# Hybrid decoder layer: first-bias products of two column chunks issued together on the two row halves

## The edit

In chunks 0 and 2 of an expert, two bias matmuls of 64 rows each now open the sums of this chunk and the next one, in two PSUM banks; the bias matmul at the end of each chunk is gone. For that the ones stand in rows 0 to 2 and 64 to 66, each half of a bias is loaded by two DMAs (one per row half), the hidden chunks use banks 0, 1, 0, 7, and the transposed gated values use bank 6 alone. The chunk waits once, at its start, for the later of its two granules. The increment of `granule_used` for the second granule moves to the first transpose behind the chunk; the wait for `at_lo` moves from `outputs` to `turn`, one step later.

```diff
--- before.py
+++ after.py
@@ -553,6 +553,8 @@
         h2_rows = h2_d.rearrange("(t p) d -> p t d", p=P)
 
 
+        HIDDEN_BANK = (0, 1, 0, 7)
+
         def hidden_granule(s):
 
             return 2 * s if s < 3 else 3 * s - 2
@@ -1711,7 +1713,7 @@
             def turn_hi(n, c):
 
                 act.wait_ge(at_psum, n + 1)
-                nc.scalar.activation(u_hi[:, c % 2, 0:256], bank[:, 6 + c % 2, 0:256], ACT.Copy, scale=1 / 1.702)\
+                nc.scalar.activation(u_hi[:, c % 2, 0:256], bank[:, 6, 0:256], ACT.Copy, scale=1 / 1.702)\
                     .then_inc(at_hi, 1)
 
             def rows_hi(n):
@@ -1721,7 +1723,10 @@
 
             def bias_half(n, e, half):
 
-                act.dma_start(bias1[half][0:3], bias_d[e, :, 1024 * half:1024 * half + 1024]).then_inc(bias1_in[half], 16)
+                for step in range(2):
+                    first = 1024 * half + 512 * step
+                    act.dma_start(bias1[half][64 * step:64 * step + 3, 0:512], bias_d[e, :, first:first + 512])\
+                        .then_inc(bias1_in[half], 16)
 
             def run(passes):
                 base = passes * STEPS
@@ -1800,7 +1805,8 @@
             link = Tally(dve, dve_own)
             mixer_dve(dve, link)
             link(nc.vector.memset(one3, 0.0))
-            nc.vector.memset(one3[0:3], 1.0).then_inc(one3_set, 1)
+            nc.vector.memset(one3[0:3], 1.0)
+            nc.vector.memset(one3[64:67], 1.0).then_inc(one3_set, 1)
 
             dve.wait_ge(sq_done, TT)
             nc.vector.tensor_scalar(ss, ss, 1.0 / D, EPS, ALU.mult, ALU.add).then_inc(rms_ready, 1)
@@ -1910,7 +1916,7 @@
 
             def gate(n, c, between=None):
 
-                hid = bank[:, c % 2].rearrange("p (n two) -> p two n", two=2)
+                hid = bank[:, HIDDEN_BANK[c]].rearrange("p (n two) -> p two n", two=2)
                 dve.wait_ge(h_done, n + 1)
                 nc.vector.tensor_scalar(glu, hid[:, 0], 7.0, None, ALU.min).then_inc(glu_ready, 1)
                 nc.vector.tensor_scalar(lin, hid[:, 1], 7.0, -7.0, ALU.min, ALU.max).then_inc(lin_ready, 1)
@@ -1923,7 +1929,7 @@
 
             def turn_lo(n, c):
                 dve.wait_ge(at_hi, n + 1)
-                nc.vector.scalar_tensor_tensor(out=u_lo[:, c % 2, 0:256], in0=bank[:, 6 + c % 2, 0:256], scalar=1 / 1.702,
+                nc.vector.scalar_tensor_tensor(out=u_lo[:, c % 2, 0:256], in0=bank[:, 6, 0:256], scalar=1 / 1.702,
                                                in1=u_hi[:, c % 2, 0:256].bitcast(F32), op0=ALU.mult, op1=ALU.subtract)\
                     .then_inc(at_lo, 1)
 
@@ -1964,7 +1970,7 @@
                     if last and c == 3:
                         split_lo(dve, g[0])
                     else:
-                        gate(n + 1, (c + 1) % 2, g[0])
+                        gate(n + 1, (c + 1) % 4, g[0])
                     for granule in g[1:]:
                         split_lo(dve, granule)
                     if not (last and c == 3):
@@ -2050,36 +2056,40 @@
                     m = nc.tensor.transpose(bank[:, 4 + k // 4, (k % 4) * P:(k % 4 + 1) * P], xg[:, k], ident)
                 m.then_inc(xt_psum, 1)
 
-            def hidden(g0, g1, c, n, expert):
-
-                hid = bank[:, c % 2]
-                if not (isinstance(n, int) and n < 2):
-                    pe.wait_ge(act_ready, n - 1)
+            def hidden(g0, g1, c, n, expert, step_before=False):
+
+                if c % 2 == 0:
+                    if not (isinstance(n, int) and n < 2):
+                        pe.wait_ge(act_ready, n - 1)
+                    pe.wait_ge(bias1_in[c // 2], expert * 32 + 32)
+                    for step in range(2):
+                        rows_b = slice(64 * step, 64 * step + 64)
+                        nc.tensor.matmul(bank[:, HIDDEN_BANK[c + step]], one3[rows_b], bias1[c // 2][rows_b, 0:512],
+                                         start=True, stop=False)
+                pe.wait_ge(lo_done, g1.n + 1)
                 for k in range(KD):
                     g = (g0, g1)[k // 4]
-                    if k % 4 == 0:
-                        pe.wait_ge(lo_done, g.n + 1)
                     cols = slice(512 * (k % 4), 512 * (k % 4) + 512)
                     rows_k = slice(k * P % 512, k * P % 512 + P)
-                    m = product(hid, t_hi[:, k // 4, rows_k], t_lo[:, k // 4, rows_k], whi[:, g.slot, cols],
-                                wlo[:, g.slot, cols], k == 0, False)
-                    if k % 4 == 3:
+                    m = product(bank[:, HIDDEN_BANK[c]], t_hi[:, k // 4, rows_k], t_lo[:, k // 4, rows_k],
+                                whi[:, g.slot, cols], wlo[:, g.slot, cols], False, k == KD - 1)
+                    if k == 3 or k == 0 and step_before:
                         m.then_inc(granule_used, 1)
-                pe.wait_ge(bias1_in[c // 2], expert * 16 + 16)
-                nc.tensor.matmul(hid, one3, bias1[c // 2][:, 512 * (c % 2):512 * (c % 2) + 512],
-                                 start=False, stop=True).then_inc(h_done, 1)
-
-            def turn(n, c):
+                m.then_inc(h_done, 1)
+
+            def turn(n, c, ends_step):
                 pe.wait_ge(act_ready, n + 1)
-
-                for j in range(2):
-                    m = nc.tensor.transpose(bank[:, 6 + c % 2, j * P:(j + 1) * P], act_t[c % 2][:, j * P:(j + 1) * P],
-                                            ident)
-                m.then_inc(at_psum, 1)
-
-            def outputs(g, n, c, expert):
-
-                pe.wait_ge(at_lo, n + 1)
+                if not (isinstance(n, int) and n == 0):
+                    pe.wait_ge(at_lo, n)
+                m = nc.tensor.transpose(bank[:, 6, 0:P], act_t[c % 2][:, 0:P], ident)
+                if ends_step:
+                    m.then_inc(granule_used, 1)
+                nc.tensor.transpose(bank[:, 6, P:2 * P], act_t[c % 2][:, P:2 * P], ident).then_inc(at_psum, 1)
+
+            def outputs(g, n, c, expert, last):
+
+                if last and c == 3:
+                    pe.wait_ge(at_lo, n + 1)
                 if c == 0:
                     pe.wait_ge(y_copied, expert + 1)
                 pe.wait_ge(lo_done, g.n + 1)
@@ -2098,8 +2108,8 @@
                 pe.wait_ge(one3_set, 1)
                 pe.wait_ge(xt_lo, passes * NE + 1)
                 hidden(g[0], g[1], 0, base, passes * NE)
-                hidden(g[2], g[3], 1, base + 1, passes * NE)
-                turn(base, 0)
+                hidden(g[2], g[3], 1, base + 1, passes * NE, True)
+                turn(base, 0, True)
 
                 def body(e, c, last):
                     n = e * 4 + base + c
@@ -2114,8 +2124,8 @@
                             pe.wait_ge(xt_lo, expert + 2)
                         hidden(ga, gb, (c + 2) % 4, n + 2, expert if c < 2 else expert + 1)
                     if not (last and c == 3):
-                        turn(n + 1, (c + 1) % 2)
-                    outputs(step_granules(c, passes, e, last)[0], n, c, expert)
+                        turn(n + 1, (c + 1) % 2, not (last and c == 2))
+                    outputs(step_granules(c, passes, e, last)[0], n, c, expert, last)
 
                 expert_loop(pe, body, passes)
```

## What the kernel has to compute

```python
def expert_block(args):
    xb, e = args
    hid = xb @ w1[e] + b1[e]
    return clamped_swiglu(hid) @ w2[e] + b2[e]
...
def clamped_swiglu(hid):
    x_glu = jnp.minimum(hid[..., ::2], SWIGLU_LIMIT)
    x_lin = jnp.clip(hid[..., 1::2], -SWIGLU_LIMIT, SWIGLU_LIMIT)
    return x_glu * jax.nn.sigmoid(SWIGLU_ALPHA * x_glu) * (x_lin + 1.0)
```

## The kernel as it stood

| what | before |
|---|---|
| median of 3 runs | 2142.35 us (2139.36 to 2142.74) |
| profiled execution: its own time | 2143.4 us |
| profiled execution: its span | 2141.6 us |
| PE busy | 2050.1 us (96%) |
| DVE busy | 1567.5 us (73%) |
| ACT busy | 1263.1 us (59%) |
| chain that ended last, on PE | 86% |
| mean granted TensorE clock | 0.976 |

### Profiler output for the unedited kernel

One profiled execution on the slowest core, in us unless ns is written; L12 is line 12 of the kernel. 1 busy time (PEld: TensorE's weight loads), 2 busy tenths in 40 slices (PEclk: granted clock), 3 DMA queues, 4 the chain that ended last, 5 costly groups with the idle time before them and its releaser, 6 DMA issues.

```text
span 2141.6 us, 27147 instructions
## 1 busy us (share of the span) xinstructions
PE 2050.1 (96%) x9517; PEld 1635.8 (76%) x9517; DVE 1567.5 (73%) x1499; ACT 1263.1 (59%) x1316; POOL 327.9 (15%) x212
## 2 busy tenths in 40 slices
PE   7999999999999999869999999999999999999993
PEld 5888887777777778757787878787878787878772
DVE  4234335466756644359999999999999999999986
ACT  4344343355555542217777777777777777777772
POOL 0000000030321300001121212121212121212142
PEclk9999999999999999969999999999999999999996
DMA  6442222212220382529999999999999999999993
GB/s 230 168 157 80 78 85 93 99 60 86 72 79 15 126 292 79 179 92 342 370 371 363 362 370 371 369 358 369 360 372 366 365 369 361 376 367 371 366 390 137
DMA packets 241082, 530.85 MB, mean 248 GB/s; under 512 B 16679, under 2 KB 28255, under 8 KB 240960
## 3 DMA queue, kind: packets, MB, share of 16 engines
q1 hardware_dynamic: 227168, 498.19, 64.4%
q0 software_dynamic: 12944, 29.38, 3.7%
q10 hardware_dynamic: 912, 2.49, 0.3%
HBM read 508.61 MB, written 38.70 MB: 256 GB/s over the span
## 4 chain that ended last, share of the span: by engine, by line
PE 86%; DVE 7%; ACT 3%; DMA 2%; issue 2%; SPq 0%; POOL 0%; POOLq 0%; DVEq 0%; ACTq 0%
PE bank L604 25%; PE bank L606 24%; PE bank L605 24%; DVE arena L1067 1%; PE bank L1367 1%; PE bank L2050 1%; DVE wlo L591 1%; PE bank L2069 1%; PE bank L1478 1%; PE bank L2076 1%; PE bank L1505 1%; ACT whi L586 1%; DMA yt_d<-arena 1%; DMA t_plain<-in_w_dram 1%; PE bank L1353 1%
## 5 line engine op out<-in xcount | busy, mean ns | idle before, releaser
L591 DVE TENSOR_TENSOR wlo<-raw,whi 128x2048 fp32r<-128x2048 f32 x316 | 722.8, 2299 | 198.1 <-ACT whi L586 189.6
L586 ACT ACTIVATE whi<-raw 128x2048 fp32r<-128x2048 f32 x316 | 602.7, 1912 | 71.5 <-PE bank L606 57.4
L604 PE MATMUL bank<-whi,t_hi 128*128 128x512 f32 x1312 | 524.0, 399 | 5.7 <-issue 2.4
L605 PE MATMUL bank<-wlo,t_hi 128*128 128x512 f32 x1312 | 513.2, 391 | 0.0
L606 PE MATMUL bank<-whi,t_lo 128*128 128x512 f32 x1312 | 513.1, 391 | 0.0
L591 DVE TENSOR_TENSOR wlo<-t_plain,whi 128x2048 fp32r<-128x2048 f32 x128 | 292.8, 2289 | 57.6 <-ACT whi L586 57.6
L604 PEld LDWEIGHTS bank<-whi,t_hi 128*128 128x128 f32 x1312 | 255.3, 195 | 67.5 <-issue 16.9
L586 ACT ACTIVATE whi<-t_plain 128x2048 fp32r<-128x2048 f32 x128 | 245.6, 1920 | 97.1 <-PE bank L606 91.2
L606 PEld LDWEIGHTS bank<-whi,t_lo 128*128 128x128 f32 x1312 | 255.0, 194 | 49.8
L605 PEld LDWEIGHTS bank<-wlo,t_hi 128*128 128x128 f32 x1312 | 255.6, 195 | 47.5 <-issue 1.0
L604 PE MATMUL bank<-t_hi,whi 128*128 128x512 f32 x608 | 246.0, 405 | 1.9 <-DVE t_lo L972 1.3
(11 more groups left out here) (286 smaller groups left out, 2284.3 us busy)
## 6 DMA issues: line engine op xcount, KB each, us to landing
raw<-in_w_dram SPq DMA_DIRECT2D x256, 1024.0 KB, 6.7
t_plain<-in_w_dram SPq DMA_DIRECT2D x128, 1024.0 KB, 7.1
raw<-in_w_in_dram SPq DMA_DIRECT2D x42, 1024.0 KB, 5.3
y_d<-cst SPq DMA_DIRECT2D x4, 2048.0 KB, 11.4
raw<-in_w_branch_ssm_dram SPq DMA_DIRECT2D x8, 1024.0 KB, 12.7
raw<-in_w_in_dram SPq DMA_DIRECT2D x8, 512.0 KB, 5.3
yt_d<-arena SPq DMA_DIRECT2D x16, 256.0 KB, 2.4
arena<-yt_d SPq DMA_DIRECT2D x4, 1024.0 KB, 9.7
```

The source lines that it names most:

```text
L586: nc.scalar.activation(whi[:, g.slot], landing[g.raw], ACT.Copy).then_inc(hi_done, 1)
L591: nc.vector.tensor_tensor(wlo[:, g.slot], landing[g.raw], whi[:, g.slot].bitcast(F32), ALU.subtract).then_inc(lo_done, 1)
L604: nc.tensor.matmul(ps, a_hi, b_hi, start=start, stop=False)
L605: nc.tensor.matmul(ps, a_hi, b_lo, start=False, stop=False)
```

## On the chip

About level: a run takes 0.29% more time than it did.

The changed kernel takes 2147.85 us (median of 11 runs, 2143.98 to 2151.96) against 2141.72 us before (11 runs, 2138.54 to 2145.16). The ratio is 1.0029, 95% interval 1.0021 to 1.0038: slower by about 6 us.

The account below looks back on a forecast made before the run. The prediction took TensorE to bound the expert stage and summed 2142.4 - 14 (overlapped bias products) + 1 (small costs) = about 2129 us, with 2119 to 2142 us in eight cases of ten.

Parts of the forecast that it names:

- TensorE limits the expert stage, and what leaves its stream is saved: Expert stage: TensorE busy all 36.00 of 36 us; work leaving its stream shortens the kernel unless another engine turns up late.
- Two bias products on the two row halves overlap, so one of two goes, 64 x 0.22 = 14 us: First-bias products of the expert chunks: issued in pairs they run together, so one of two goes, saving 14 us.
- Going from half rows back to all rows costs some hundredths of a microsecond per pair, 1 to 3 us in all: TensorE's stream at each bias pair: returning to all rows may cost some hundredths of a microsecond, 1 to 3 us in all.
- Half as many waits ahead of odd chunks: Ahead of odd chunks: fewer waits may give back as much as the return to all rows costs, 1 to 3 us.
- The evidence for the overlap: Second bias: sixteen row-quarter products of 1056 ns all start between 940.2 and 943.0 us, taken to show that such products overlap.
- The wait for both granules has 1.3 us in hand: Start of a chunk: VectorE ends the pair of granules at 1422.98, the chunk begins at 1424.3, leaving 1.3 us in hand.
- VectorE's share rises to about 95%: Expert stage: VectorE's busy share rises from 93% to about 95%, just off the limit.
- The chain to the token rows' low part hangs on the transposes and moves along with them: Once per expert, chunk start: low part ready 1415.37, start 1415.50; the wait moves with the transposes, neither growing nor repaired.
- The bias rows might land late: Bias loads, needed some 5.4 us earlier: 0.8 us late per expert loses 26 us, about 2155 us; slower given 0.08.

## Afterwards

### Why the prediction was wrong

The forecast was 2129 us, 13 us faster; the kernel became 6 us slower and lies outside the range of 2119 to 2142 us.

**The main cause of the slowdown is the switch of TensorE between all-row and half-row products.** It costs 0.30 us for each pair of 64-row bias products, and the overlap of the two gives back only 0.23. A full product, the pair and the next three full products start 0.32, 0.32, 0.34 and 0.23 us apart, where an undisturbed stream has 0.227 throughout. So a pair costs 0.53 us against 0.45 for the two products it replaces. With the opening products put back on all 128 rows and everything else of the change left in, they cost 0.45 us and the kernel took 2142.94 us against 2141.26 before (ratio 1.0006, 0.9997 to 1.0015). With the kernel before altered only in that its bias products use 64 rows, the kernel took 2168.41 us, 27 us more, though no product was longer.

**A second effect, of some 7 us, came on top.** Once per expert TensorE waits, ahead of the pair, for the low part of the next expert's token rows, and that low part did not come earlier when the bias product left the stream. With the pair put ahead of this wait the kernel took 2139.64 us against 2141.51 before (ratio 0.9991, 0.9982 to 1.0000), with every pair on half rows as in the change: without the wait the switch alone did not make the kernel slower than before.

Point by point:

- *TensorE limits the expert stage, and what leaves its stream is saved.* Right except ahead of that wait. There TensorE came 0.23 us earlier and waited 0.21 us longer, so what one of the four bias products gave was lost again.
- *Two bias products on the two row halves overlap, so one of two goes, 64 x 0.22 = 14 us.* The overlap is right. Both lasted 0.39 us together, and with both on the same half 0.60 us; that kernel was 10 us slower than the changed one. The Trainium skill, page "TensorE: Matmul & The Clock Gate", Part 3, says that products on distinct row groups run at the same time with starts about 4 ns apart. The trace agrees: in the expert stage the two starts of a pair lie 3 to 6 ns apart.
- *Going from half rows back to all rows costs some hundredths of a microsecond per pair, 1 to 3 us in all.* This is the step that failed; no row stood behind its size. The cost measured 0.30 us per pair: 0.09 on the way in, 0.09 on the way back, and 0.11 because the second full product starts late as well (0.34 instead of 0.23). That is 64 x 0.30 = 19 us, so the sum is -14.5 + 19 = +5 us, where 6 were measured. The weight loads (PEld) show what happens on the way back. First the changed kernel, then the same kernel with the opening products on all rows, whose second one starts at 1434.30:

```profile
1434.07 0.10 PEld L2067 LDWEIGHTS bank<-u_plain,arena 64*128 64x128 bf16 x2 [0.35 <-issue]
1434.39 0.19 PEld L606 LDWEIGHTS bank<-whi,t_hi 128*128 128x128 f32 x1 [0.23 <-issue]
```

```profile
1434.30 0.19 PEld L606 LDWEIGHTS bank<-whi,t_hi 128*128 128x128 f32 x1
```

  With all rows the first full product's load starts together with the bias product ahead of it and is hidden behind it. With half rows it starts only 0.32 us after the pair, together with its own product (1434.39), and the next load follows at 1434.50. The late load of the pair itself is nothing new: in the kernel before, too, the bias product's load (1402.61) stands at the product's start (1402.62). Half as many waits ahead of odd chunks gave back nothing that can be measured: the kernel with this and all-row products was level with the one before. The Trainium skill, page "TensorEngine Tiling (Array Packing)", Tiling Modes, Key Properties, says that changing the tiling mode drains TensorE. The late loads fit that, and the 0.30 us are its price here; the drain itself can't be seen in the trace.
- *The evidence for the overlap* was sixteen second-bias products on row quarters, starting within 2.8 us. It was one run by itself, with TensorE idle for 1.58 us ahead of it and 4.78 us behind it, so it showed the gain and could not show a switch. The pair pays for one every time.
- *The wait for both granules has 1.3 us in hand.* Right: the kernel with this wait and all-row products was level with the one before. Only in the last expert TensorE stood still for 2.26 us at this wait.
- *VectorE's share rises to about 95%.* It didn't: VectorE was busy 33.40 of 36 us, 93%, since the stream became slower.
- *The chain to the token rows' low part hangs on the transposes and moves along with them.* Wrong, and this failed step cost some 7 us. Counted from the start of the chunk before, that low part is ready after 1414.14 + 1.23 - 1406.62 = 8.75 us in the kernel before and after 1415.33 + 1.22 - 1407.82 = 8.73 us in the changed one. Here is the start of that chunk in the kernel before, and then the changed kernel from the start of its chunk on, with what holds the low part:

```profile
1406.62 0.48 PE L604 MATMUL bank<-whi,t_hi 128*128 128x512 f32 x1
```

```profile
1407.82 0.48 PE L606 MATMUL bank<-whi,t_hi 128*128 128x512 f32 x1
...
1410.83 1.92 ACT L588 ACTIVATE whi<-t_plain 128x2048 fp32r<-128x2048 f32 x1 [1.69 <-PE bank L608]
...
1412.79 2.29 DVE L593 TENSOR_TENSOR wlo<-t_plain,whi 128x2048 fp32r<-128x2048 f32 x1 [1.21 <-ACT whi L588]
```

  ScalarE waits for TensorE to release a granule in the middle of the chunk, VectorE waits for ScalarE, and the low part comes behind that split. The bias product at the chunk's end had stood beside this chain. Once it was gone, TensorE reached the wait 0.2 us earlier and waited longer: the low part was ready 0.22 us after the start of the last product ahead of the wait (1415.15) in the kernel before, and 0.43 us after it (1416.12) in the changed kernel. With the pair put ahead of that wait the opening shrank from 0.77 to 0.53 us, and the kernel took 8 us less than the changed one.

  An estimate from these rows: had the low part moved along by its 0.21 us, this opening would have cost 0.56 us instead of 0.77, and the kernel would have been some 2 us faster than before instead of 6 slower. The kernel before also lost 0.24 us at this wait, partly by waiting and partly because the second full product came late (0.33 us behind the first); most of a switch would have fallen into that time. So the loss took both: the switch, 19 us, is the larger by far, and the two shares can't simply be added.
- *The bias rows might land late.* They didn't: from 1000 to 2040 us the trace shows no wait of TensorE but the 29 for the low part, 4.8 us together.

### What to carry to other kernels

Products on part of the rows overlap, but each group of them pays for a way in and a way back; here 0.30 us, more than one 512-column product of 0.23. Two of them inside a stream of all-row products lose, and a group must save more than the switch, by being longer or by lying where TensorE waits anyway. When evidence for a gain comes from a long run, count how often the change pays its entry and exit.

What leaves an engine's stream ahead of a wait is saved only if the chain that ends the wait gets shorter too. And a bit of work that depends on nothing recent belongs ahead of a wait, not behind it: moving the pair there was worth 8 us.

### What was not expected of the hardware

One bias product on 64 rows and the same product on 128 rows last 387 and 389 ns, and yet the first costs the stream 0.25 us more (27 us over the kernel with all 128 of its bias products so). The busy time of the product doesn't show it, since it lies in the distances to its neighbours: TensorE still counts as busy all 36.00 us of the stretch from 1400 us in that kernel, while it gets through 162 products, against 167 in the kernel before. From 1000 to 2080 us it is 4826 against 4952, 2.5% fewer. The stretch from 1400 us of the kernel with half-row bias products:

```profile
1400.00:1436.00 36.00, 36.00 (x162) 27.94 (x161) 32.78 (x30) 26.18 (x23) 7.38 (x4) 1.00 0.98 353
```
